# A hybrid decoder layer on eight cores: the next group's Q/K projection and rope moved into the current group's last tile

## The chip, the cores and the metric

One Trainium2 chip, eight cores, one launch. Each core works on its own 2048 prompt tokens (and a halo of 128 tokens before them) and on its own 16 of the 128 sample sequences; nothing is exchanged between cores. The metric is the time on the device of the slowest core, in microseconds (us). TensorE does the matrix products, VectorE (DVE) and ScalarE (ACT) the elementwise work and the evictions of PSUM, GpSimd (POOL) small statistics, residual adds and copies, and SyncE (SP) issues most transfers. Each engine runs its own instructions in program order and waits at semaphores for the others.

## The reference

For each token x of 1024 channels:

- h = RMSNorm(x); one projection [q | k | v | u] = h @ w_in gives 8 query heads and 2 key/value heads of 64 channels, and 512 pooling channels u.
- q and k are rotated (rope); attention is causal in a sliding window of 128 tokens, with a learned sink logit per head.
- u goes through trailing means over 2, 4, 8 and 16 positions (one length for each of four channel groups), minus the token itself, and a linear map per group.
- mix = concat(RMSNorm(attn), RMSNorm(pool)) @ w_out, and x += RMSNorm(mix).
- Then an MLP with squared ReLU (1024 to 4096 and back), and a gated embedding term.

The 16384 prompt tokens attend to themselves; the 128 sample sequences of 8 tokens attend to a given state of 128 keys and values. Rotated keys, values and the last u of both are outputs too.

## The kernel before

A core has 16 prompt tiles of 128 tokens and one sample tile. Phase A (attention, pooling, mix) runs over five groups, `groups = [[0..4],[5..8],[9..12],[13..16],[17]]`, where tile 0 is the halo and 17 is the sample tile. After a barrier on all engines phase B (MLP and gate) runs over the same tiles. The change is in phase A alone.

A small scheduler (`Sched`) records every operation with the buffers that it reads and writes, in the order in which the Python code calls it, and turns dependences between engines into semaphore waits. The order of the calls is therefore the order on each engine. Dependences are by buffer name: `hT`, `qT`, `kT`, `vE`, `ubuf` and `tmpA` are one name each, and each of the eight PSUM banks is one.

One group goes like this:

- **A1** (for each token block): ScalarE squares x (L564), GpSimd makes the reciprocal root (`rstd_op`, L203 and L205), VectorE scales x into `xn` (`A1s`, L571), TensorE transposes `xn` into bank 7 (L214), VectorE evicts it with the gain into `hT` (`transposes8`, L220). A1 of the next group is spread over the tiles of the current one: `A1a`, `A1s` and `A1b` for one block in each tile.
- **A2, Q and K**: three pairs of chunks (two of q, one of k), each chunk eight matmuls into one of banks 0 to 3 (`proj_chunk`, L537); for each pair six VectorE instructions of `rope_pair` (L516 to L522) read the two banks and write `qT` or `kT`. The tables come from `rope_tables_split`, whose three parts run in tiles 0 to 2 of the group before.
- **A2, u and v**: four chunks of u into banks 4 to 7, evicted by ScalarE into `ubuf` (L693); `A3` makes the window sums on VectorE (L597, L605) into `rT`; then v (L704) into banks 0 and 1, evicted into `vE` (L708).
- **The tile loop** over the group's four tiles: `S2pool` (L773, bank 6), `S2stats` (squares on ScalarE, `rstd_op`), `S3add` of the tile before (GpSimd, L821, x += tmpA), the attention `S1` of the next tile, `S2cat` (ScalarE, L789 and L791), `S2b` (transposes of `cat`, and `catT` evicted by VectorE, L220), then `S3`: the mix (L804) into banks 2 and 3 for even and 4 and 5 for odd tiles, a square of it on ScalarE (L810), `rstd_op`, and two VectorE instructions (L815) that read the mix's banks and write `tmpA`. In the last tile there is no next attention.
- At the group's end four GpSimd copies (L860 to L865) carry the last block of `kT` and `vE` and the last 16 columns of `ubuf` to the halo place of the next group.
- In the sample group GpSimd makes the window sums, and behind them it issues the four loads of the state keys (`build_state_kT`), which TensorE transposes and ScalarE evicts.

The order in one tile is, cut short:

```
S2pool(ti); S2stats(ti)
S3add(*pend)                      # the tile before
nh = A1a(gi + 1, nxt[ti])
S1(ti + 1, ...) with S2cat(ti) inside,   or S2cat(ti) in the last tile
S2b(ti, t)
A1s(nh)
S2norm(ti + 1)                    # not in the last tile
S3(ti, t)
A1b(nh)
rparts[ti]()                      # rope tables, tiles 0 to 2
```

Of the kernel before, what the change touches and what calls it, by code (L numbers as in the profile page):

```python
# [101 lines left out]
def build_nc():  # L102
# [76 lines left out]
    def POOL(fn, r=(), w=()):  # L179
        return S.add("pool", fn, r, w)  # L180
# [59 lines left out]
    qT = sb("qT", [128, 4, 512], BF16)  # L240
    kT = sb("kT", [128, 2, 640], BF16)
    kf = sb("kf", [128, 2, 128])
    vE = sb("vE", [128, 5, 2, 65], BF16)
    vf = sb("vf", [128, 128])
    ubuf = sb("ubuf", [128, 4, 528])
    sA = sb("sA", [128, 528])
# [41 lines left out]
    for si, lo in enumerate((0, 1)):  # L288
        DVE(lambda e, si=si, lo=lo: e.tensor_scalar(
            out=mbias[:, si, :].rearrange("k (p x) -> k p x", p=2),  # L290
# [220 lines left out]
    def rope_pair(bankA, bankB, ccol, n, dstA, dstB, dres, f32dst=None):  # L511
        Cc = cosT[:, ccol:ccol + n]
        Sc = sinT[:, ccol:ccol + n]
        A = ps[:, bankA, 0:n]
        B = ps[:, bankB, 0:n]
        DVE(lambda e: e.tensor_tensor(out=rt[0][:, 0:n], in0=A, in1=Cc, op=ALU.mult), r=[("ps", bankA), "cosT"], w=["rt0"])  # L516
        DVE(lambda e: e.tensor_tensor(out=rt[1][:, 0:n], in0=B, in1=Sc, op=ALU.mult), r=[("ps", bankB), "sinT"], w=["rt1"])
        DVE(lambda e: e.tensor_tensor(out=rt[2][:, 0:n], in0=B, in1=Cc, op=ALU.mult), r=[("ps", bankB), "cosT"], w=["rt2"])
        DVE(lambda e: e.tensor_tensor(out=rt[3][:, 0:n], in0=A, in1=Sc, op=ALU.mult), r=[("ps", bankA), "sinT"], w=["rt3"])
        DVE(lambda e: e.tensor_tensor(out=dstA, in0=rt[0][:, 0:n], in1=rt[1][:, 0:n], op=ALU.subtract),  # L520
            r=["rt0", "rt1"], w=[dres])
        DVE(lambda e: e.tensor_tensor(out=dstB, in0=rt[2][:, 0:n], in1=rt[3][:, 0:n], op=ALU.add),  # L522
            r=["rt2", "rt3"], w=[dres])
        if f32dst is not None:
            off = f32dst
            POOL(lambda e: e.tensor_tensor(out=kf[:, 0, :], in0=rt[0][:, off:off + 128], in1=rt[1][:, off:off + 128],
                                           op=ALU.subtract), r=["rt0", "rt1"], w=["kf"])
            POOL(lambda e: e.tensor_tensor(out=kf[:, 1, :], in0=rt[2][:, off:off + 128], in1=rt[3][:, off:off + 128],
                                           op=ALU.add), r=["rt2", "rt3"], w=["kf"])
# [3 lines left out]
    def proj_chunk(bank, chunk, c0, n):  # L533
        def f(e):
            last = None
            for k in range(8):
                last = e.matmul(ps[:, bank, 0:n], lhsT=wi[:, k, chunk * 128:(chunk + 1) * 128], rhs=hT[:, k, c0:c0 + n],  # L537
                                start=(k == 0), stop=(k == 7))
            return last
        PE(f, r=WI_ALL + ["hT"], w=[("ps", bank)])  # L540
# [16 lines left out]
    def A1a(gi, t):  # L557
        tiles = groups[gi]
        real = [t_ for t_ in tiles if t_ != 0]
        xt = tmpA[:] if t == 0 else xall[:, t - 1, :]  # L560
        xres = "tmpA" if t == 0 else ("x", t - 1)
        blk = 0 if t == 0 else (real.index(t) + 1)
        s0 = stat_slot(1)
        ACT(lambda e, xt=xt, s0=s0: e.activation(out=junk[:], in_=xt, func=AF.Square, accum_out=stat[:, s0:s0 + 1]),  # L564
            r=[xres], w=["junk", ("st", s0)])
        rstd_op(stat[:, s0:s0 + 1], 1, D, stat[:, s0:s0 + 1], [("st", s0)], [("st", s0)])
        return (blk, xt, xres, s0)

    def A1s(h):
        blk, xt, xres, s0 = h  # L570
        DVE(lambda e, xt=xt, s0=s0: e.tensor_scalar(out=xn[:], in0=xt, scalar1=stat[:, s0:s0 + 1], scalar2=None,  # L571
                                                    op0=ALU.mult), r=[xres, ("st", s0)], w=["xn0"])

    def A1b(h):
        blk = h[0]
        transposes8(xn, "xn0", 7, hT[:, :, blk * 128:(blk + 1) * 128], "hT", gain_ap=gcol[:, 0:8].unsqueeze(2))

    def A1(gi):
        for t in groups[gi]:
            h = A1a(gi, t)  # L580
            A1s(h)
            A1b(h)

    def A3(gi, tiles, real, ntr, sample, n):
# [38 lines left out]
        else:  # L623
# [25 lines left out]
            for b in range(16):  # L649
                DMA_SP(uout_s[b, 7:15, :], uo[b * 8:(b + 1) * 8, :], "d_uos", r=["tmpA"], w=[("uout_s", b)])  # L650

    A1(0)
    for gi, tiles in enumerate(groups):
        sample = (gi == 4)
# [7 lines left out]
            kv_segs = [(0, 128, 0), (128, 512, 128)]  # L662
        else:
            kv_segs = [(128, ntr * 128, 128)]
        pair_i = 0
        for (ca, cb_, dest, di) in PAIRS:
            if dest == "q":
                c0, n, tc0 = 128, ntr * 128, 128
            else:
                c0, n, tc0 = c_lo, ncols, tabcol  # L670
            segs = [(c0, n, tc0)] if dest == "q" else kv_segs
            for (sc0, sn, stc) in segs:
                bA = 2 * (pair_i % 2)
                pair_i += 1
                proj_chunk(bA, ca, sc0, sn)
                proj_chunk(bA + 1, cb_, sc0, sn)
                if dest == "q":
                    rope_pair(bA, bA + 1, stc, sn, qT[:, di, 0:sn], qT[:, di + 1, 0:sn], "qT")
                else:
                    f32off = None  # L680
                    if (gi == 3 and sc0 == 128) or sample:
                        f32off = (sn - 128)
                    rope_pair(bA, bA + 1, stc, sn, kT[:, 0, sc0:sc0 + sn], kT[:, 1, sc0:sc0 + sn], "kT", f32dst=f32off)
        for g in range(4):
            for (sc0, sn, _stc) in kv_segs:
                ub = 4 + g
# [80 lines left out]
        def S2pool(ti):  # L767
            qcol = ti * 128

            def fpool(e, qcol=qcol):  # L770
                last = None
                for g in range(4):
                    last = e.matmul(ps[:, 6, g * 128:(g + 1) * 128], lhsT=rT[:, g, qcol:qcol + 128], rhs=pw[:, g, :],  # L773
                                    start=(g == 0), stop=(g == 3), skip_group_check=True)
                return last
            PE(fpool, r=["rT", "pw"], w=[("ps", 6)])
# [10 lines left out]
        def S2cat(ti):  # L787
            s0 = s2slot[ti]
            ACT(lambda e, s0=s0: e.activation(out=cat[:, 0:512], in_=attn_f[:], func=AF.Copy, scale=stat[:, s0:s0 + 1]),  # L789
                r=["attn_f", ("st", s0)], w=["cat"])  # L790
            ACT(lambda e, s0=s0: e.activation(out=cat[:, 512:1024], in_=ps[:, 6, :], func=AF.Copy,  # L791
                                              scale=stat[:, s0 + 1:s0 + 2]), r=[("ps", 6), ("st", s0)], w=["cat"])

        def S2b(ti, t):
            transposes8(cat, "cat", 7, catT[:], "catT", gain_ap=gcol[:, 16:24].unsqueeze(2))
# [30 lines left out]
        nxt = groups[gi + 1] if gi + 1 < len(groups) else []  # L826
        pend = None
        rparts = rope_tables_split(nxt[0] * 128, len(nxt) * 128, 128) if nxt else []
        for ti, t in enumerate(real):
            S2pool(ti)  # L830
            S2stats(ti)
            if pend is not None:
                S3add(*pend)
                pend = None
            nh = A1a(gi + 1, nxt[ti]) if ti < len(nxt) else None
            if ti + 1 < ntr:
                S1(ti + 1, real[ti + 1], hook=lambda rd, r, ti=ti: S2cat(ti) if (rd == 0 and r == 1) else None)
            else:
                S2cat(ti)
            S2b(ti, t)  # L840
            if nh is not None:
                A1s(nh)
            if ti + 1 < ntr:
                S2norm(ti + 1)
            S3(ti, t)
            pend = (ti, t)
            if nh is not None:
                A1b(nh)
            if rparts and ti < 3:
                rparts[ti]()  # L850
            if ti == 0 and gi == 0:
                load_spool()
            if ti == 0 and gi == 1:
                late_loads()
        if pend is not None:
            S3add(*pend)
        S.mark("g%d_A4" % gi)
        if gi < 3:
            lastb = ntr
            POOL(lambda e, lastb=lastb: e.tensor_copy(out=kT[:, :, 0:128], in_=kT[:, :, lastb * 128:(lastb + 1) * 128]),  # L860
                 r=["kT"], w=["kT"])
            POOL(lambda e, lastb=lastb: e.tensor_copy(out=vE[:, 0, :, :], in_=vE[:, lastb, :, :]), r=["vE"], w=["vE"])
            POOL(lambda e, n=n: e.tensor_copy(out=sA[:, 0:64].rearrange("c (g t) -> c g t", g=4),
                                              in_=ubuf[:, :, n:n + 16]), r=["ubuf"], w=["sA"])
            POOL(lambda e: e.tensor_copy(out=ubuf[:, :, 0:16], in_=sA[:, 0:64].rearrange("c (g t) -> c g t", g=4)),  # L865
                 r=["sA"], w=["ubuf"])

    issue_conv(16)
    S.mark("phaseA")
# [427 lines left out]
```

How the kernel before makes its waits and increments, by code:

```python
        def emit(engname, eng):  # L1149
            for op in S.ops:
                if op["eng"] != engname:
                    continue
                for (k, v) in op["waits"]:
                    eng.wait_ge(sems[k], v)
                if op["fn"] is None:
                    continue
                inst = op["fn"](eng)
                if op["sig"]:
                    inst.then_inc(sems[op["semkey"]], 16 if op["dma"] is not None else 1)
            if engname == "sp":
                for k, v in final_waits.items():
                    eng.wait_ge(sems[k], v)
```

## Time and profile before

| | us |
|---|---|
| runs | 1339.61 and 1446.69, median 1393.15 |
| profiled execution | 1339.25 |
| its span, slowest core (core 4) | 1337.7 |
| spans of the other cores | 1330.1 to 1337.6 |
| TensorE matmul busy | 1010.1 (76%) |
| VectorE busy | 446.0 (33%) |
| ScalarE busy | 373.9 (28%) |
| GpSimd busy | 217.5 (16%) |

The span runs from the first to the last instruction of the core; the profiled execution's own time holds a little more than it. Busy time is the sum of an engine's instructions; matmuls overlap in their pipeline, so TensorE's is an upper measure. The mean granted TensorE clock of the cores is 0.828 to 0.834 of full speed, and the medians of the two halves of the chip are 1334.6 and 1334.5 us. Phase A takes the first half of the span and phase B the second.

### The profile page before, as it was taken

How to read it: one execution, taken by the hardware profiler on the slowest of the kernel's cores; microseconds unless marked ns; L12 is line 12 of the kernel's file. 1: busy time of each engine (PE TensorE's matmuls, PEld its weight loads, DVE VectorE, ACT ScalarE, POOL GpSimd, SP SyncE). 2: the span in 40 equal slices, each digit the busy share in tenths (PEclk: the TensorE clock that was granted, in tenths of full speed). 3: DMA queues.
4: the chain of work that ended last, by engine and by line, in shares of the span. 5: the costliest groups of instructions: out<-in, count | busy, mean ns of one | idle time of the engine just before them, and what ended most of it. 6: DMA issues, size and time to landing. Idle time of an engine off the chain costs nothing.

```text
span 1337.7 us, 16315 instructions; the slowest of 8 cores (1330.1 to 1337.7 us)
## 1 busy us (share of the span) xinstructions
PE 1010.1 (76%) x5588; PEld 507.4 (38%) x5588; DVE 446.0 (33%) x702; ACT 373.9 (28%) x712; POOL 217.5 (16%) x321
## 2 busy tenths in 40 slices
PE   0176758758767664696599879989799879997894
PEld 0143424424433333363244434444344434444552
DVE  0444436446445242001322243331432133413412
ACT  0213423332341431432232133310332124303212
POOL 3100320231231124000202011111012011201202
PEclk9996668668678576555699889999899889998997
DMA  9942272832441350200754323543135332543570
GB/s 190 231 104 33 39 106 32 91 46 32 46 50 23 48 64 10 35 1 1 174 190 152 122 95 96 160 161 121 37 134 190 119 127 85 205 164 126 178 251 32
DMA packets 47597, 137.12 MB, mean 103 GB/s; under 512 B 8045, under 2 KB 27373, under 8 KB 37228
## 3 DMA queue, kind: packets, MB, share of 16 engines
q1 hardware_dynamic: 19884, 108.29, 24.1%
q0 software_dynamic: 27632, 27.79, 16.8%
q8 instruction: 46, 0.75, 0.2%
q14 instruction: 35, 0.29, 0.1%
HBM read 154.39 MB, written 28.44 MB: 137 GB/s over the span
## 4 chain that ended last, share of the span: by engine, by line
PE 65%; DVE 12%; issue 8%; ACT 6%; DMA 5%; POOL 2%; SPq 1%; DVEq 0%; POOLq 0%; ACTq 0%
PE ps L1026 18%; PE ps L996 16%; PE ps L804 8%; PE ps L537 6%; PE ps L1070 5%; PE ps L447 3%; PE ps L453 3%; DMA ang<-pos 2%; PE ps L456 2%; PE ps L214 2%; DVE catT L220 2%; DVE ffbuf L1043 2%; PE ps L488 2%; DVE hT L952 1%; DVE sA L597 1%
## 5 line engine op out<-in xcount | busy, mean ns | idle before, releaser
L996 PE MATMUL ps<-hT,ring 128*128 128x512 bf16 (+2 forms) x1280 | 256.1, 361 | 39.3 <-ACT hr L1001 32.3
L1026 PE MATMUL ps<-ring,h1T 128*128 128x512 bf16 x1088 | 244.2, 387 | 0.6 <-DMA ring<-scr_dn 0.6
L996 PEld LDWEIGHTS ps<-hT,ring 128*128 128x128 bf16 x1280 | 128.0, 101 | 162.5 <-issue 57.7
L1026 PEld LDWEIGHTS ps<-ring,h1T 128*128 128x128 bf16 x1088 | 107.7, 99 | 134.1 <-issue 12.0
L1003 DVE TENSOR_TENSOR h1T<-hr 128x512 bf16<-128x512 bf16 (+2 forms) x160 | 86.3, 547 | 168.6 <-ACT hr L1001 168.4
L1001 ACT ACTIVATE hr<-ps 128x512 bf16<-128x512 f32 (+2 forms) x160 | 84.5, 533 | 180.5 <-PE ps L996 152.0
L804 PE MATMUL ps<-wo,catT 128*128 128x512 bf16 x272 | 102.1, 557 | 29.5 <-DVE catT L220 25.3
L203 POOL TENSOR_SCALAR stat<-stat 128x1 f32<-128x1 f32 (+1 forms) x86 | 19.0, 220 | 565.7 <-ACT junk L783 246.0
L537 PE MATMUL ps<-hT,wi 128*128 128x512 bf16 (+1 forms) x448 | 88.1, 363 | 24.3 <-DVE hT L220 16.2
L1035 DVE COPY ffbuf<-ps 128x512 f32<-128x512 f32 x34 | 23.5, 692 | 212.3 <-ACT junk L1033 212.3
L214 PE MATMUL ps<-ident_b,xn 128*128 128x128 bf16 x280 | 24.6, 239 | 75.8 <-POOL stat L203 53.6
L1092 POOL TENSOR_TENSOR xall<-xall,ffbuf 128x1024 f32<-128x1024 f32 x17 | 40.1, 2362 | 250.0 <-DVE ffbuf L1088 154.8
L1033 ACT ACTIVATE junk<-ps 128x512 bf16<-128x512 f32 x34 | 20.3, 598 | 205.8 <-PE ps L1026 204.7
L461 ACT ACTIVATE PT<-ps 128x512 bf16<-128x512 f32 x100 | 57.5, 594 | 55.1 <-PE ps L456 53.8
L804 PEld LDWEIGHTS ps<-wo,catT 128*128 128x128 bf16 x272 | 35.0, 133 | 92.7 <-issue 88.0
L537 PEld LDWEIGHTS ps<-hT,wi 128*128 128x128 bf16 x448 | 41.9, 106 | 69.4 <-issue 37.4
L1070 PE MATMUL ps<-wg,hT 128*128 128x512 bf16 x272 | 66.3, 388 | 0.0
L815 DVE SCALAR_TENSOR_TENSOR tmpA<-ps,stat,gtab 128x512 f32<-128x512 f32 x34 | 25.5, 751 | 118.6 <-POOL stat L205 116.4
L205 POOL TENSOR_TENSOR stat<-stat,neghalf 128x1 f32<-128x1 f32 (+1 forms) x86 | 59.0, 686 | 13.1 <-POOL stat L203 0.5
L810 ACT ACTIVATE junk<-ps 128x1024 bf16<-128x1024 f32 x17 | 17.4, 1025 | 155.6 <-PE ps L804 155.6
L447 PE MATMUL ps<-mbias,ident_b 128*128 128x512 bf16 x64 | 31.2, 487 | 34.0 <-ACT PT L461 25.6
L214 PEld LDWEIGHTS ps<-ident_b,xn 128*128 128x128 bf16 x280 | 20.4, 107 | 83.1 <-issue 78.3
(171 smaller groups left out, 1154.6 us busy)
## 6 DMA issues: line engine op xcount, KB each, us to landing
ring<-scr_up SPq DMA_DIRECT2D x40, 1024.0 KB, 6.0
ring<-scr_dn SPq DMA_DIRECT2D x40, 1024.0 KB, 5.9
xall<-xin SPq DMA_DIRECT2D x17, 512.0 KB, 20.8
y<-xall SPq DMA_DIRECT2D x17, 512.0 KB, 3.0
scr_up<-w_up POOLq DMA_DIRECT2D x8, 1024.0 KB, 14.8
scr_dn<-w_down POOLq DMA_DIRECT2D x8, 1024.0 KB, 12.3
wi<-w_in POOLq DMA_DIRECT2D x8, 352.0 KB, 19.9
wo<-w_out POOLq DMA_DIRECT2D x2, 1024.0 KB, 45.5
```

The lines of the kernel that those rows point to most:

```text
L205: POOL(lambda e: e.tensor_tensor(out=out_ap, in0=out_ap, in1=neghalf[:, 0:n], op=ALU.pow), r=list(wres) + ["neghalf"], w=wres)
L214: last = e.transpose(out=bt[:, k * 128:(k + 1) * 128], in_=src_bf[:, k * 128:(k + 1) * 128], identity=ident_b[:])
L447: e.matmul(ps[:, sbk, :], lhsT=ident_b[:], rhs=pe_mask, start=True, stop=False, skip_group_check=True)
L453: e.matmul(o, lhsT=blk[0](r), rhs=qT[32 * r:32 * r + 32, 2 * p, qcol:qcol + 128], start=first, stop=False, tile_position=(32 * r, 0), skip ...
L461: ACT(lambda e, sbk=sbk, pt=pt: e.activation(out=pt, in_=ps[:, sbk, :], func=AF.Exp, scale=0.125), r=[("ps", sbk)], w=[("PT", set_i, r)])
L537: last = e.matmul(ps[:, bank, 0:n], lhsT=wi[:, k, chunk * 128:(chunk + 1) * 128], rhs=hT[:, k, c0:c0 + n], start=(k == 0), stop=(k == 7))
L804: last = e.matmul(ps[:, ob0 + n_, :], lhsT=catT[:, k, :], rhs=wo[:, k, n_ * 512:(n_ + 1) * 512], start=(k == 0), stop=(k == 7))
L996: last = e.matmul(ps[:, bank, 0:N], lhsT=buf[:, k, mi * 128:(mi + 1) * 128], rhs=hT2[:, k, 0:N], start=(k == 0), stop=(k == 7))
L1001: ACT(lambda e, bank=bank, hrt=hrt, N=N: e.activation(out=hrt[:, 0:N], in_=ps[:, bank, 0:N], func=AF.Relu), r=[("ps", bank)], w=[("hr", m ...
L1003: DVE(lambda e, m=m, hrt=hrt, N=N: e.tensor_tensor(out=h1T[:, m, 0:N], in0=hrt[:, 0:N], in1=hrt[:, 0:N], op=ALU.mult), r=[("hr", m % 2)], ...
L1026: last = e.matmul(ps[:, ti, :], lhsT=h1T[:, cb * 8 + ci, ti * 128:(ti + 1) * 128], rhs=buf[:, ci, :], start=(cb == 0 and ci == 0), stop=(c ...
L1070: e.matmul(ps[:, gb + n_, :], lhsT=hT3[:, k, ti * 128:(ti + 1) * 128], rhs=wg[:, k, n_ * 512:(n_ + 1) * 512], start=(k == 0), stop=False)
```

## The change

A new function `A2qk(gj)` holds the Q/K projection and rope of group `gj`, as it stood at the group's start, and `carry_halo` holds the four copies. Group 0 still calls `A2qk` at its start. For every later group it is called inside the last tile of the group before, between `S2cat` and `S2b`, with `carry_halo` ahead of it. A1 of the next group's last block has its square, scale and statistics (`A1a`, `A1s`) moved to the end of the tile before the last, and its transposes and eviction (`A1b`) ahead of `carry_halo`. u, A3 and v stay at the group's start. From group 3 to the sample group there is one block, whose A1 runs in tile 0 as before.

```
+    def A2qk(gj):
+        tiles_ = groups[gj]
+        ntr_ = len([t_ for t_ in tiles_ if t_ != 0])
+        sample_ = (gj == 4)
+        kv_segs_ = [(0, 128, 0), (128, 512, 128)] if gj == 0 else [(128, ntr_ * 128, 128)]
+        pair_i = 0
+        for (ca, cb_, dest, di) in PAIRS:
+            segs = [(128, ntr_ * 128, 128)] if dest == "q" else kv_segs_
+            for (sc0, sn, stc) in segs:
+                bA = 2 * (pair_i % 2)
+                pair_i += 1
+                proj_chunk(bA, ca, sc0, sn)
+                proj_chunk(bA + 1, cb_, sc0, sn)
+                if dest == "q":
+                    rope_pair(bA, bA + 1, stc, sn, qT[:, di, 0:sn], qT[:, di + 1, 0:sn], "qT")
+                else:
+                    f32off = None
+                    if (gj == 3 and sc0 == 128) or sample_:
+                        f32off = (sn - 128)
+                    rope_pair(bA, bA + 1, stc, sn, kT[:, 0, sc0:sc0 + sn], kT[:, 1, sc0:sc0 + sn], "kT", f32dst=f32off)
+
+    def carry_halo(gi, ntr, n):
+        lastb = ntr
+        POOL(lambda e, lastb=lastb: e.tensor_copy(out=kT[:, :, 0:128], in_=kT[:, :, lastb * 128:(lastb + 1) * 128]),
+             r=["kT"], w=["kT"])
+        POOL(lambda e, lastb=lastb: e.tensor_copy(out=vE[:, 0, :, :], in_=vE[:, lastb, :, :]), r=["vE"], w=["vE"])
+        POOL(lambda e, n=n: e.tensor_copy(out=sA[:, 0:64].rearrange("c (g t) -> c g t", g=4),
+                                          in_=ubuf[:, :, n:n + 16]), r=["ubuf"], w=["sA"])
+        POOL(lambda e: e.tensor_copy(out=ubuf[:, :, 0:16], in_=sA[:, 0:64].rearrange("c (g t) -> c g t", g=4)),
+             r=["sA"], w=["ubuf"])
...
-        pair_i = 0
-        for (ca, cb_, dest, di) in PAIRS:
...
+        if gi == 0:
+            A2qk(0)
...
+        L = ntr - 1
+        nh_last = None
         for ti, t in enumerate(real):
+            last_it = (ti == L and bool(nxt))
             S2pool(ti)
             S2stats(ti)
             if pend is not None:
                 S3add(*pend)
                 pend = None
-            nh = A1a(gi + 1, nxt[ti]) if ti < len(nxt) else None
+            nh = A1a(gi + 1, nxt[ti]) if (ti < len(nxt) and not (ti == L and L > 0)) else None
             if ti + 1 < ntr:
                 S1(ti + 1, real[ti + 1], hook=lambda rd, r, ti=ti: S2cat(ti) if (rd == 0 and r == 1) else None)
             else:
                 S2cat(ti)
+            if last_it:
+                if nh is not None:
+                    A1s(nh)
+                    A1b(nh)
+                    nh = None
+                if nh_last is not None:
+                    A1b(nh_last)
+                if gi < 3:
+                    carry_halo(gi, ntr, n)
+                A2qk(gi + 1)
             S2b(ti, t)
...
             if nh is not None:
                 A1b(nh)
+            if ti == L - 1 and L < len(nxt):
+                nh_last = A1a(gi + 1, nxt[L])
+                A1s(nh_last)
             if rparts and ti < 3:
                 rparts[ti]()
...
-        if gi < 3:
...
```

## Rows read from the trace of the kernel before

**Rows 1.** Groups by line: operation, count, busy us and mean ns, idle before, releasers.
```profile
L804 PE MATMUL ps<-wo,catT 128*128 128x512 bf16 x272 | 102.1, 557 | 29.5 <-DVE catT L220 25.3 <-DVE stat L500 4.2
L537 PE MATMUL ps<-hT,wi 128*128 128x512 bf16 (+1 forms) x448 | 88.1, 363 | 24.3 <-DVE hT L220 16.2 <-DVE rt L519 5.4 <-ACT ubuf L689 2.7
```

**Rows 2.** Chain of waits, 174 to 232 us: start us, us, what.
```profile
196.93 19.43 PE ps L537 x80
...
216.50 0.61 ACT ubuf L693
...
227.52 0.06 DVE rT L605
...
228.36 0.58 PE ps L773 x4
```

**Rows 3.** Timeline of TensorE, seam 0 to 1: start, us, operation, idle before, releaser.
```profile
182.86 1.01 PE L214 MATMUL ps<-ident_b,cat 128*128 128x128 bf16 x8 [7.51 <-ACT cat L791]
185.35 6.27 PE L804 MATMUL ps<-wo,catT 128*128 128x512 bf16 x16 [1.48 <-DVE catT L220]
...
216.19 1.06 PE L704 MATMUL ps<-wi,hT 128*128 128x128 bf16 x16
```

**Rows 4.** Timeline of VectorE, the same seam.
```profile
178.58 1.22 DVE L220 TENSOR_TENSOR hT<-ps,gcol 128x1024 bf16<-128x1024 bf16 x1
183.98 1.23 DVE L220 TENSOR_TENSOR catT<-ps,gcol 128x1024 bf16<-128x1024 bf16 x1 [4.18 <-PE ps L214]
185.12 0.74 DVE L571 TENSOR_SCALAR xn<-xall,stat 128x1024 bf16<-128x1024 f32 x1
194.05 1.61 DVE L815 SCALAR_TENSOR_TENSOR tmpA<-ps,stat,gtab 128x512 f32<-128x512 f32 x2 [8.19 <-POOL stat L205]
...
213.41 0.69 DVE L522 TENSOR_TENSOR kT<-rt 128x512 bf16<-128x512 f32 x1
```

**Rows 5.** Timeline of ScalarE and GpSimd, the same seam.
```profile
179.95 1.06 ACT L564 ACTIVATE junk<-xall 128x1024 bf16<-128x1024 f32 x1
180.97 2.35 POOL L821 TENSOR_TENSOR xall<-xall,tmpA 128x1024 f32<-128x1024 f32 x1
...
198.09 0.40 POOL L860 COPY kT<-kT 128x256 bf16<-128x256 bf16 x1
...
199.03 0.24 POOL L865 COPY ubuf<-sA 128x64 f32<-128x64 f32 x1
```

**Rows 6.** Windows: length, busy us of PE, PEld, DVE, ACT, POOL; PEclk; DMA.
```profile
185.35:191.60 6.25, 6.25 (x19) 2.30 (x20) 0.51 (x1) 0.00 (x0) 0.00 (x0) 0.57 0.60 123
...
196.93:200.50 3.57, 3.57 (x9) 1.28 (x10) 0.00 (x0) 0.00 (x0) 3.08 (x6) 0.50 0.02 5
...
209.50:216.20 6.70, 6.70 (x33) 3.02 (x32) 4.39 (x7) 1.80 (x3) 0.00 (x0) 1.00 0.25 40
...
517.69:520.29 2.60, 2.60 (x31) 2.60 (x32) 2.39 (x5) 0.28 (x1) 1.35 (x1) 0.64 0.00 0
```

**Rows 7.** Timeline of three engines at seam 3 to 4.
```profile
498.75 1.61 DVE L815 SCALAR_TENSOR_TENSOR tmpA<-ps,stat,gtab 128x512 f32<-128x512 f32 x2 [6.08 <-POOL stat L205]
...
502.02 2.34 POOL L821 TENSOR_TENSOR xall<-xall,tmpA 128x1024 f32<-128x1024 f32 x1
...
512.36 1.95 PE L537 MATMUL ps<-hT,wi 128*128 128x128 bf16 x32
...
516.47 0.28 DVE L516 TENSOR_TENSOR rt<-ps,cosT 128x128 f32<-128x128 f32 x1
...
517.46 1.74 DVE L520 TENSOR_TENSOR qT<-rt 128x128 bf16<-128x128 f32 x1
517.69 2.60 PE L537 MATMUL ps<-hT,wi 128*128 128x128 bf16 x29 [3.39 <-DVE rt L519]
...
522.48 0.51 DVE L522 TENSOR_TENSOR kT<-rt 128x128 bf16<-128x128 f32 x1
...
522.78 0.36 POOL L625 COPY us<-ubuf 128x128 f32<-128x128 f32 x1
```

More of the change, by code:

```diff
@@ L664, in build_nc @@
             kv_segs = [(128, ntr * 128, 128)]
-        pair_i = 0
-        for (ca, cb_, dest, di) in PAIRS:
[L667 to L683, printed above, removed]
+        if gi == 0:
+            A2qk(0)
         for g in range(4):
@@ L857, in build_nc @@
         S.mark("g%d_A4" % gi)
-        if gi < 3:
[L859 to L866, printed above, removed]
     issue_conv(16)
```

## The prediction

> **What bounds the kernel now.** On the page TensorE is busy for 76% of the span, more than twice any other engine, so the question is where it idles. The groups by line name the idle time near this change: 24.3 us before the projection L537, mostly on hT, and 29.5 us before the mix L804, nearly all on catT [rows 1]. The changed code stands at four seams: groups 0→1, 1→2 and 2→3 with 512 new tokens, and 3→4 with 128. I worked on the first; the pattern of its rows stands three times.
>
> The chain of waits from 196.93 us says what to measure at a seam [rows 2]. All 80 projection matmuls are on it, then the last eviction of u (L693), then A3's adds on VectorE up to rT, and then the next pooling matmul, L773. So **the end of the u projection** is what the next group waits for, whatever else is earlier. Before, u ends where L704 starts, at 216.19 [rows 3].
>
> TensorE's own rows at the seam show two holes: 7.51 us until cat is there, and from the mix's end at 185.35+6.27=191.62 to 196.93, but for eight transposes, until hT of the last block is there [rows 2, 3]. The diff puts the Q/K projection into the first and takes away the cause of the second.
>
> **The change, wide seams (three of them).** Each step follows its queue.
>
> 1. *Last block's A1 moved forward.* Its square (L564, 1.06 us), which stood behind the statistics on ScalarE, now stands ahead of them, so cat comes some 1.2 us later, under the projection: nothing. Its xn (L571, 0.74 us) now follows hT of block 2, which ends at 178.58+1.22=179.80; so xn is there at 180.5 [rows 4, 5]. The transposes of it start at once, hT's eviction starts 1.12 us after them (as catT's does: 182.86 to 183.98) and takes 1.22 us. With the 0.14 us from catT's end (183.98+1.23) to L804's start, the projection starts at 180.55+1.12+1.22+0.14=183.0 [rows 3, 4]. That is 13.9 us earlier than 196.93, but it is also the moment at which cat used to be ready (182.86). **The first hole is not filled; it is split** by eight transposes.
>
> 2. *Q/K burst on TensorE, ropes on VectorE.* The last rope instruction ended at 213.41+0.69=214.10, 17.17 us after the projection's start [rows 2, 4]. TensorE issues the 48 matmuls sooner: eight in 3.57 us, and 40 at (216.19-196.93-3.57)/72=0.218 us, 12.3 us [rows 2, 3, 6]. The five us between were hidden by u and v; now catT's eviction stands behind all 18 rope instructions on VectorE, which is in order, and the mix behind catT on TensorE. So ropes end at 200.2, catT at 201.4, and the mix starts at 201.5 instead of 185.35, after some 5.4 us in which TensorE waits behind the cat transposes.
>
> 3. *The next wait.* u's first chunk goes to bank 4. Tile 3's mix uses banks 4 and 5 (ob0 = 2+2*(3%2)). So u waits for the first L815, which ends at 194.05+0.75, near half of its pair's 1.61 us, with some 0.1 us to start: 9.55 us after the mix began [rows 3, 4]. hT used to hold the projection until 196.93, 11.6 us after the mix; this wait is 2 us shorter, not gone. u starts at 211.05.
>
> 4. *u itself.* 32 matmuls at 0.218 us are 7.0 us; with a start like the present projection's they are 3.57+24*0.218=8.8 us. Which? The mix runs mostly at the lower level (granted 0.57, between 1.2 and 2.4 GHz), and the nearest row for a burst after a hole of this size, L537 at 517.69 after 3.39 us, was granted 0.64 for its 2.60 us [rows 6, 7]. I take the slow start: u ends at 219.85, **3.7 us later** than 216.19. Lower bound: full clock at once, +1.9 us.
>
> The Trainium skill (TensorE: Matmul & The Clock Gate, HAM oscillation) speaks against this edit: bursts with long waits between them each pay their way up to the full clock. By it the one warm-up becomes two, which is the +3.7; without it, +1.9. The 0.64 agrees.
>
> 5. *Halo copies.* From 198.09 to 199.27 now on GpSimd; they move to behind S3add of tile 2 (2.35 us), which starts about 182.2 when the statistics come 1.2 us later, and end near 186, before the first rope [rows 5]. kT's halo is written before K's rope at about 196. S3add of tile 3 and the next converting DMA keep their order behind them, off the path. No DMA is moved, and SP's queue is untouched. Were the copies on the path they would cost 1.2 us. At 2→3 the two kf instructions come earlier with the ropes; emit_kv_out reads kf long after.
>
> Sum for three wide seams: 3*3.7=+11 us; between 3*1.9=+5.7 and, with u all at the lower level (32 at twice 0.218 are 14 us), 3*8.9=+26.7.
>
> **The narrow seam, 3→4.** hT has been there since tile 0, so here the hole is truly used: 48 matmuls of 128 columns (32 took 1.95 us) run as soon as the pooling matmul is done, and only the ropes set the time [rows 7]. They start at L815's end, 498.75+1.61=500.36, and took 522.48+0.51-516.47=6.5 us before, in which one L520 took 1.74 us beside GpSimd's add. The add of tile 2 runs from 502.02 now, so I keep the 6.5. catT follows at 506.9 for 1.23 us, the mix at 508.25, u 9.55 us later at 517.8. 32 matmuls take 1.95 to 3.0 us, so u is evicted by 520.3 to 521.2. GpSimd is then still in S3add of tile 3: L815's pair starts 8.70 us after the mix and takes 1.61, to 518.56; the add of 2.34 us ends at 521.0. There the copy of u starts, which was at 522.78: **-1.8 us**; the state-key DMAs and their transposes follow that chain. Ends: -1.3 (u slow) and -3.3 (no L520 held up).
>
> The Trainium skill (SBUF — State Buffer, Who interferes with whom) has a VectorE instruction with two SBUF inputs wait until a GpSimd instruction that reads SBUF is done. By it the second L520, due near 502.9, waits until the add's end at 504.36, and the ropes end at 506.4 instead of 506.9; the sum would be half a us lower. The 1.74 us row agrees.
>
> **Sum.** +11-1.8=+9.2 us on the profiled execution's 1339.25 us: **1348 us**. Of the two runs shown, 1339.61 is this level; 1446.69, and with it the median 1393.15, no row here explains, and the forecast is on the level of the profile. Its own range, from u at full clock (+5.7-1.8) to no gain at the narrow seam and one us more at each wide one (+14), is 1343 to 1353.
>
> **The rivals.**
> - *The clock is held* (0.20). If the Q/K burst keeps the clock up across catT's wait, the mix takes 16*0.218=3.5 instead of 6.27 us and u starts at full: 1.9-2.8=-0.9 us a wide seam, 1339.25-2.7-1.8=1335 us. For: u was granted 1.00 at the burst's end [rows 6]. Against: the projection after the hole of 5 us was granted 0.50 for 3.57 us, and the new hole is longer.
> - *u all at the lower level* (0.07). +26.7-1.8=+25: 1364 us. For: the mix, 16 matmuls in a row, hardly rises (0.57). Against: eight matmuls were enough for the present projection.
> - *Both bursts stay low* (0.06), **slower by over 2%**. The projection cut in two never reaches the full clock: Q/K takes 48*0.44=21 instead of 12.3 us, which carries ropes and catT with it, and u 14: 8.7+8.9=17.6 us a seam, 1339.25+52.8-1.8=1390 us. It decides once a wide seam costs more than (26.8+1.8)/3=9.5 us. Against: the same eight matmuls.
> - *The edit does what it is written to do* (0.03): both holes of a wide seam close (7.5+5.3 us) and nothing opens. 3*12.8+1.8=40 us: 1299 us, faster by over 2%. Against: VectorE's order, step 2, and the bank, step 3.
>
> **How the numbers follow.** The forecast has 0.64. Two per cent, 26.8 us, is about what a measurement can tell from no change. Forecast, first and second rival lie within: 0.91; slower 0.06; faster 0.03. The range takes in the held clock at 1335 and a few us beyond the forecast's own end: 1333 to 1357.
>
> **What would show it.** In the changed kernel's profile the Q/K matmuls of seam 0→1 start some 8 us behind the pooling matmul; catT's eviction follows the last rope; L804 has 5 to 6 us of idle time before it, released by catT; L537 is split, and its second part waits 3 us for tmpA's L815. From the pooling matmul's end (182.86-7.51=175.35) to L704, 40.8 us become 44.5. A mix granted over 0.9 means the first rival; a u burst at 0.5 throughout the second. Wrong would be a u that starts right behind the mix, or a catT that comes ahead of the ropes.

## The result, and the profile after

The changed kernel takes 1344.71 us (median of 11 runs, 1343.83 to 1349.12); the kernel before, run beside it, 1339.03 us. The ratio is 1.0052, 95% interval 1.004 to 1.0063: **slower by half a per cent**, well clear of the measurement. (One of the ten runs of before, the 1446.69, fell into a disturbed state that the comparison leaves out; it alone had put the median of the two first runs at 1393.15.) The profiled execution took 1344.68 us, with a span of 1343.1 us on its slowest core, core 3.

In the changed kernel the mix is L818, its two VectorE readers L829, u's eviction L707, v L718, the pooling matmul L787 and the residual add L835. The groups by line of the kernel after show where TensorE idles now (columns as in [rows 1]):

```profile
L818 PE MATMUL ps<-wo,catT 128*128 128x512 bf16 x272 | 98.9, 543 | 43.0 <-DVE catT L220 38.8 <-DVE stat L500 4.2
...
L537 PE MATMUL ps<-hT,wi 128*128 128x512 bf16 (+1 forms) x448 | 92.6, 370 | 27.1 <-DVE tmpA L829 15.9 <-DVE hT L220 6.1 <-ACT ubuf L703 2.7
```

Against [rows 1], the wait for hT before the projection fell from 16.2 to 6.1 us, and two others grew: for catT before the mix from 25.3 to 38.8, and a new one for tmpA, 15.9 us.

TensorE's timeline at seam 0→1 of the kernel after, core 3, shows both (for [rows 3]):

```profile
181.60 1.01 PE L214 MATMUL ps<-ident_b,xn 128*128 128x128 bf16 x8 [5.25 <-DVE xn L571]
184.16 12.59 PE L537 MATMUL ps<-hT,wi 128*128 128x512 bf16 x48 [1.55 <-DVE hT L220]
196.59 0.61 PE L214 MATMUL ps<-ident_b,cat 128*128 128x128 bf16 x8
202.69 4.96 PE L818 MATMUL ps<-wo,catT 128*128 128x512 bf16 x16 [5.49 <-DVE catT L220]
210.97 8.75 PE L537 MATMUL ps<-hT,wi 128*128 128x512 bf16 x32 [3.33 <-DVE tmpA L829]
219.56 1.06 PE L718 MATMUL ps<-wi,hT 128*128 128x128 bf16 x16
```

From the pooling matmul's end (181.60-5.25=176.35) to v are 43.2 us; they were 40.8. The first hole is cut in two, not filled, and behind the Q/K burst stand a hole of 5.5 us and one of 3.3 us. The chain of waits of the kernel after names their causes (for [rows 2]):

```profile
200.71 0.06 DVE kT L522
...
201.32 1.23 DVE catT L220
...
202.69 4.97 PE ps L818 x16
...
210.07 0.76 DVE tmpA L829
...
210.97 8.77 PE ps L537 x32
...
219.88 0.61 ACT ubuf L707
```

The last rope, catT, the mix, the first reader of its banks, u: each step waits for the one before. Before, 80 projection matmuls stood here in one piece.

The windows of the kernel after, core 3, give the granted clock (columns as in [rows 6]): the mix of seam 0→1, the hole behind it, u, then u of seam 1→2 and the mix of seam 2→3.

```profile
202.69:207.65 4.96, 4.95 (x16) 1.77 (x16) 0.00 (x0) 0.00 (x0) 0.00 (x0) 0.72 0.00 0
207.65:210.97 3.32, 0.00 (x0) 0.03 (x1) 0.79 (x2) 1.11 (x2) 0.73 (x2) 1.00 0.00 0
210.97:219.56 8.59, 8.59 (x32) 3.56 (x33) 0.71 (x1) 1.79 (x3) 3.17 (x2) 0.80 0.28 30
...
320.11:327.01 6.90, 6.90 (x32) 3.13 (x33) 0.70 (x1) 1.79 (x3) 3.17 (x2) 1.00 0.09 9
417.92:424.40 6.48, 6.48 (x16) 2.19 (x16) 0.00 (x0) 0.00 (x0) 0.00 (x0) 0.54 0.00 0
```

The mix ran at 0.72 and 0.54 where [rows 6] had 0.57, and u once at 0.80 and once at 1.00.

The seams of all cores can be set side by side. The table has, as a mean over the eight cores and from the TensorE timeline of each, the time from the end of the last pooling matmul of a group to the first v of the next one; then the time from the sample group's v to phase B's first transpose, and phase B.

| us | seam 0→1 | 1→2 | 2→3 | 3→4 | sample group | phase B |
|---|---|---|---|---|---|---|
| before | 40.8 | 40.2 | 42.1 | 26.6 | 122.6 | 689.6 |
| after | 43.3 | 42.0 | 45.8 | 24.4 | 121.7 | 692.0 |
| cat first | 36.6 | 36.6 | 37.8 | 24.4 | 121.3 | 690.9 |
| u's banks | 38.3 | 39.6 | 40.7 | 22.9 | 122.9 | 691.4 |
| both | 31.5 | 32.7 | 32.9 | 23.0 | 122.7 | 691.6 |
| A1 alone | 34.0 | 33.6 | 35.3 | 26.6 | 122.5 | 689.7 |
| u's hole filled | 41.6 | 42.5 | 44.2 | 24.3 | 121.2 | 690.4 |
| catT's hole filled | 42.6 | 41.9 | 44.4 | 24.3 | 121.7 | 689.7 |
| both holes filled | 40.1 | 40.1 | 41.4 | 24.2 | 121.4 | 688.6 |

The wide seams lose 2.5+1.8+3.7=8.0 us, the narrow seam with what hangs on it wins 2.2+0.9=3.1. Phase B, whose code is the same, is 2.4 us longer; what lies between the seams is 0.8 us shorter. The lower rows are the experiments below; in "u's banks" cores 0 and 1 were granted 0.81 in the Q/K burst of seam 1→2 and took 41.6 us there, the other six 39.0.

### The profile page after: what moved, and what is told of

Its sections match the earlier page's. It is cut to its first block, busy times and chain, and to the rows that moved or that the text cites. A ratio compares the mean times of both kernels' runs of the same rounds, so it can differ in the third digit from the quotient of the medians.

```text
span 1343.1 us, 16316 instructions; the slowest of 8 cores (1336.5 to 1343.1 us)
## 1 busy us (share of the span) xinstructions
PE 1010.8 (75%) x5588; PEld 507.3 (38%) x5588; DVE 443.8 (33%) x702; ACT 373.3 (28%) x712; POOL 217.2 (16%) x321
## 4 chain that ended last, share of the span: by engine, by line
PE 65%; DVE 14%; issue 8%; ACT 5%; DMA 4%; POOL 3%; SPq 1%; DVEq 0%; POOLq 0%; ACTq 0%
PE ps L1047 18%; PE ps L1017 16%; PE ps L818 7%; PE ps L537 6%; PE ps L1091 5%; PE ps L447 2%; PE ps L453 2%; DMA ang<-pos 2%; PE ps L456 2%; PE ps L214 2%; DVE catT L220 2%; DVE ffbuf L1064 2%; PE ps L488 2%; DVE sA L597 1%; DVE hT L973 1%
## 5 line engine op out<-in xcount | busy, mean ns | idle before, releaser
L1017 PE MATMUL ps<-hT,ring 128*128 128x512 bf16 (+2 forms) x1280 | 256.6, 362 | 38.9 <-ACT hr L1022 32.9
L818 PE MATMUL ps<-wo,catT 128*128 128x512 bf16 x272 | 98.9, 543 | 43.0 <-DVE catT L220 38.8
L537 PE MATMUL ps<-hT,wi 128*128 128x512 bf16 (+1 forms) x448 | 92.6, 370 | 27.1 <-DVE tmpA L829 15.9
L203 POOL TENSOR_SCALAR stat<-stat 128x1 f32<-128x1 f32 (+1 forms) x86 | 18.5, 215 | 571.8 <-ACT junk L797 224.5
L1113 POOL TENSOR_TENSOR xall<-xall,ffbuf 128x1024 f32<-128x1024 f32 x17 | 40.1, 2362 | 249.2 <-DVE ffbuf L1109 153.8
L818 PEld LDWEIGHTS ps<-wo,catT 128*128 128x128 bf16 x272 | 34.2, 130 | 103.5 <-issue 96.8
L537 PEld LDWEIGHTS ps<-hT,wi 128*128 128x128 bf16 x448 | 42.1, 106 | 76.7 <-issue 47.6
L829 DVE SCALAR_TENSOR_TENSOR tmpA<-ps,stat,gtab 128x512 f32<-128x512 f32 x34 | 25.5, 751 | 117.3 <-POOL stat L205 115.1
## 6 DMA issues: line engine op xcount, KB each, us to landing
wi<-w_in POOLq DMA_DIRECT2D x8, 352.0 KB, 23.2
```

What stands on the lines that cost most here:

```text
L818: last = e.matmul(ps[:, ob0 + n_, :], lhsT=catT[:, k, :], rhs=wo[:, k, n_ * 512:(n_ + 1) * 512], start=(k == 0), stop=(k == 7))
L1017: last = e.matmul(ps[:, bank, 0:N], lhsT=buf[:, k, mi * 128:(mi + 1) * 128], rhs=hT2[:, k, 0:N], start=(k == 0), stop=(k == 7))
L1113: POOL(lambda e, t=t, thb=thb: e.tensor_tensor(out=xall[:, t, :], in0=xall[:, t, :], in1=thb, op=ALU.add), r=[("ff", ti), ("x", t)], w=[(" ...
```

## The experiments

All are timed against the kernel before in the same rounds. A sum over runs of different rounds is taken from the ratios, times 1339 us: the kernel after is then 7.0 us slower than before. Edits are to the changed kernel, but for the last. The theory is the forecast's: catT is late behind the ropes, u waits for the mix's bank, and the clock starts twice. Its rivals: the clock alone, VectorE as the bound, or a loss that is not at the seams.

**The narrow seam alone, and the wide seams alone.**

```
-            last_it = (ti == L and bool(nxt))
+            last_it = (ti == L and gi == 3)
...
-        if gi == 0:
-            A2qk(0)
+        if gi < 4:
+            A2qk(gi)
```

This is the narrow one; the wide one has `gi < 3` and `gi == 0 or gi == 4` there. In the narrow one A1 and the halo copies of the wide groups are back in their old places too.

> Only the narrow seam (group 3 to 4) keeps the moved projection and rope; the three wide seams are as before the change. If the narrow seam is worth what the trace after shows (the first copy of u comes 23.4 us behind the pooling matmul instead of 26.2), the time is 1339.0 - 2.8 = 1336.2 us. Rival: what is won there is lost again in the wait for the state keys' transfer behind it; then 1339.0.

> Only the three wide seams keep the change. If they hold the whole loss, as the forecast says (their lengths from the pooling matmul to v grew by 2.4, 1.5 and 3.7 us in the trace after), the time is 1339.0 + 7.6 = 1346.6 us, and more than after's 1344.7. Rival: the loss is not at the seams (start-up, transfers, the MLP phase): then it stays near 1345 and the narrow seam is worth nothing.

Measured: narrow alone 1337.29 us, ratio 0.9982 (0.9969 to 0.9995); wide alone 1348.09 us, ratio 1.0061 (1.004 to 1.0081). By the ratios the gain is 2.4 us and the loss 8.2, and they add up to the whole within their intervals. The loss comes with the change at the wide seams.

**cat first.** The transposes and the eviction of cat go ahead of the projection at the wide seams.

```
+                if gi < 3:
+                    S2b(ti, t)
                 A2qk(gi + 1)
-            S2b(ti, t)
+            if not (last_it and gi < 3):
+                S2b(ti, t)
```

> At the wide seams the transposes and the eviction of cat stand ahead of the projection and ropes; all else as after. Account of the forecast (catT late behind 18 ropes): the mix follows the Q/K burst directly, at 198.5 instead of 202.7 on the trace's time, at the full clock (3.5 us instead of 5.0), u starts at 205 instead of 211: 5.8 us less a seam, 7 with a warm u; 1344.7 - 3*5.8 = 1327 us, and 1323 with u warm. Rival, the clock: catT's place costs only the cold mix, 1.5 to 3 us a seam: 1338. Rival, the rope is the bound: L829 is then held behind the ropes and u starts as late as before: 1344.

Measured: 1323.07 us, ratio 0.9884 (0.9857 to 0.9911). Its TensorE timeline, slowest core:

```profile
185.40 1.01 PE L214 MATMUL ps<-ident_b,cat 128*128 128x128 bf16 x8 [2.53 <-ACT cat L805]
186.21 11.82 PE L537 MATMUL ps<-hT,wi 128*128 128x512 bf16 x48
197.87 3.62 PE L818 MATMUL ps<-wo,catT 128*128 128x512 bf16 x16
204.81 8.75 PE L537 MATMUL ps<-hT,wi 128*128 128x512 bf16 x32 [3.33 <-DVE tmpA L829]
```

catT's hole is gone and the mix runs at the full clock (3.62 us). u's wait and its slow start are as they were, 3.33 and 8.75 us. So 1323 came out by luck as the figure that was expected for a u at the full clock: u was slow, and the seams won 6.7, 5.4 and 8.0 us where 5.8 were expected. VectorE is not the bound here: its last rope of the seam starts at 201.99 and L829 only at 203.91, after an idle wait for GpSimd:

```profile
201.99 0.69 DVE L522 TENSOR_TENSOR kT<-rt 128x512 bf16<-128x512 f32 x1
203.91 1.60 DVE L829 SCALAR_TENSOR_TENSOR tmpA<-ps,stat,gtab 128x512 f32<-128x512 f32 x2 [1.22 <-POOL stat L205]
```

**u's banks.** The chunks of u begin in the banks that the mix does not use.

```
-                ub = 4 + g
+                ub = 4 + g if gi == 0 else (6, 7, 4, 5)[g]
```

> u's four chunks go to banks 6, 7, 4, 5 instead of 4, 5, 6, 7 in groups 1 to 4; all else as after. Account of the forecast (u waits for the mix's bank): u follows the mix with no hole, 3.3 us less at each wide seam, and u is at the full clock, 1.8 and 1.5 us less where it was not: 1344.7 - 13 = 1331.5 us; with u as cold as now 1334.8. At the narrow seam nothing: GpSimd's add is the gate. Rival: u is not the gate of the next group (v, the ropes or the attention are): 1344.7.

Measured: 1329.13 us, ratio 0.9932 (0.9907 to 0.9957). TensorE's timeline of core 4 (on its slowest core the 48 matmuls of the second seam took 14.39 us, at a granted clock of 0.81 for most of them):

```profile
202.22 4.95 PE L818 MATMUL ps<-wo,catT 128*128 128x512 bf16 x16 [5.49 <-DVE catT L220]
207.01 7.10 PE L537 MATMUL ps<-hT,wi 128*128 128x512 bf16 x32
```

u follows the mix at once and at the full clock, while the hole before the mix is as in the kernel after: the two waits are separate. At the narrow seam v comes 1.5 us earlier, but the sample group takes 1.2 us more: GpSimd's add stays the gate, as expected (the first copy of u comes 23.2 us behind the pooling matmul on core 4; in the kernel after it was 23.4).

**Both.**

> Both mends together: cat's transposes and eviction ahead of the projection and ropes at the wide seams, and u's chunks in banks 6, 7, 4, 5. If the two waits are separate terms, as the account says, they add up: u follows the mix at once and at the full clock, 3.3+1.8 us less a seam than with cat first alone (1323.1): 1323.1 - 15 = 1308 us, against 1339.2 of before. Rival: VectorE is the next bound (18 ropes, then L829, then A3's adds): u's third chunk then waits for its bank behind the ropes, and 1316 to 1320 is left.

Measured: 1312.38 us, ratio 0.9778 (0.9761 to 0.9794). This is a version that beats both kernels. Its timeline, slowest core:

```profile
181.84 1.01 PE L214 MATMUL ps<-ident_b,xn 128*128 128x128 bf16 x8 [5.25 <-DVE xn L571]
185.33 1.01 PE L214 MATMUL ps<-ident_b,cat 128*128 128x128 bf16 x8 [2.48 <-ACT cat L805]
186.13 11.73 PE L537 MATMUL ps<-hT,wi 128*128 128x512 bf16 x48
197.70 3.62 PE L818 MATMUL ps<-wo,catT 128*128 128x512 bf16 x16
201.15 7.10 PE L537 MATMUL ps<-hT,wi 128*128 128x512 bf16 x32
208.09 1.06 PE L718 MATMUL ps<-wi,hT 128*128 128x128 bf16 x16
```

96 matmuls in one piece; what is left of the seam's idle time is ahead of them (5.25 and 2.48 us, for xn and cat). By the ratios the two mends win 36.7 us of after's time together, 22.5 and 16.1 each alone; the second brings 14.2 on top of the first, where 15 were expected. At the three wide seams of the table they add up: 34.0 us against 20.1 and 12.5. The two waits are separate terms.

**A1 alone.** Of the change only A1's last block stays moved; Q/K and the halo copies go back to the group's start.

```
-        if gi == 0:
-            A2qk(0)
+        A2qk(gi)
...
-                if gi < 3:
-                    carry_halo(gi, ntr, n)
-                A2qk(gi + 1)
...
+        if gi < 3:
+            carry_halo(gi, ntr, n)
```

> Of the change only the A1 of the next group's last block stays moved forward; Q/K projection, ropes and halo copies are back at the group's start, at all four seams. Account: hT is there before the mix ends, so the projection follows the mix with no hole of 5.3 us and no second start of the clock, while the mix starts 1.3 us later, as cat does: 4.9 us less a wide seam than before, 1339.2 - 14.7 = 1324.5 us. So the moved projection would have turned a gain into the loss. Rival: the projection then waits at the banks or the ropes behind L829, and the time is that of before, 1339; or the moved projection is the useful part, and this is no better than after, 1344.7.

Measured: 1320.43 us, ratio 0.9844 (0.9825 to 0.9864). Its timeline, slowest core:

```profile
187.30 5.64 PE L817 MATMUL ps<-wo,catT 128*128 128x512 bf16 x16 [1.48 <-DVE catT L220]
192.78 17.45 PE L537 MATMUL ps<-hT,wi 128*128 128x512 bf16 x80
```

The projection follows the mix with no hole, and 17.45 us for 80 matmuls is the full clock from the first on. The wide seams win 6.8, 6.6 and 6.8 us on the kernel before, where 4.9 were expected. So the change holds a gain of 21 us (by the ratios), and moving Q/K and the halo copies on top of it, in the order that was chosen, costs 28.

**Filling u's hole, catT's hole, and both.** Matmuls whose result nothing reads keep TensorE busy while it waits: 7 in u's hole (the first call), 22 in catT's (the second).

```
+    def fill(bank, count):
+        def f(e):
+            last = None
+            for i in range(count):
+                last = e.matmul(ps[:, bank, :], lhsT=wi[:, i % 8, 0:128], rhs=hT[:, i % 8, 128:640], start=(i == 0),
+                                stop=(i == count - 1))
+            return last
+        PE(f, r=WI_ALL + ["hT"], w=[("ps", bank)])
...
         if gi == 0:
             A2qk(0)
+        elif gi < 4:
+            fill(6, 7)
...
             S2b(ti, t)
+            if last_it and gi < 3:
+                fill(6, 22)
```

> As after, with seven more matmuls of 512 columns, whose result nothing reads, between the last mix and u's projection of groups 1 to 3, in the hole in which TensorE waits for bank 4. They take 1.5 to 3.0 us, so u does not start later. If the hole is what brings u's clock down, u runs at the full level, 7.0 us instead of 8.75 and 8.5 at two of the three seams: 1344.7 - 3.3 = 1341.4 us. Rival: u's clock was set by the mix before it and the matmuls change nothing: 1344.7; or they take power or time and it is slower.

> As after, with 22 more matmuls of 512 columns, whose result nothing reads, behind the transposes of cat at the wide seams, in the 5.5 us in which TensorE waits for catT. At 0.218 us each they take 4.8 us. If that wait is what brings the mix's clock down, the mix takes 3.6 us instead of 5.0, 5.0 and 6.6: 1344.7 - 5.9 = 1339 us, and 1336 if u then also starts at the full clock. This is the first rival of the forecast (the clock is held), made true by force. If the clock falls nevertheless, the matmuls last over 5.5 us and the mix starts later: 1345 to 1350.

> As after, with both idle stretches of the wide seams filled: 22 matmuls behind the transposes of cat and seven ahead of u, whose results nothing reads. With the first fill alone the mix took 3.6 us but u then 8.4 to 10.0, so the seams stayed at 42.6, 41.9 and 44.4 us. If the clock is a term of its own beside the two waits, u now takes 7.0 us too and the seams are 43.3-1.4-1.8=40.1, 40.5 and 41.4 us: 1344.7 - 9 = 1335.5 us, the price that the forecast gave to its first rival (the clock is held). Rival: the 1.8 us that stay idle after the seven are enough for the clock to fall inside u: 1340 as with one fill.

Measured: u's hole 1339.56 us, ratio 0.9995 (0.9984 to 1.0006); catT's hole 1340.34 us, ratio 0.9999 (0.9987 to 1.0011); both 1333.26 us, ratio 0.9942 (0.9926 to 0.9959). Timelines of TensorE, first with u's hole filled:

```profile
208.77 1.67 PE L687 MATMUL ps<-hT,wi 128*128 128x512 bf16 x7
212.26 7.07 PE L537 MATMUL ps<-hT,wi 128*128 128x512 bf16 x32 [1.81 <-DVE tmpA L840]
```

then with catT's hole filled:

```profile
195.18 4.91 PE L687 MATMUL ps<-hT,wi 128*128 128x512 bf16 x22
200.83 3.61 PE L827 MATMUL ps<-wo,catT 128*128 128x512 bf16 x16 [0.74 <-DVE catT L220]
207.77 9.99 PE L537 MATMUL ps<-hT,wi 128*128 128x512 bf16 x32 [3.32 <-DVE tmpA L838]
```

and with both (core 5):

```profile
191.62 4.91 PE L687 MATMUL ps<-hT,wi 128*128 128x512 bf16 x22
197.26 3.61 PE L829 MATMUL ps<-wo,catT 128*128 128x512 bf16 x16 [0.74 <-DVE catT L220]
200.72 1.67 PE L687 MATMUL ps<-hT,wi 128*128 128x512 bf16 x7
204.20 7.07 PE L537 MATMUL ps<-hT,wi 128*128 128x512 bf16 x32 [1.81 <-DVE tmpA L840]
```

Each filled hole lets the burst behind it run at the full clock. With catT's alone filled, u lost most of what the mix won: it took 9.99 us against 8.75, so that seam 0→1 had 42.6 us for 43.3. At the three wide seams the fills win 2.2 (catT's) and 2.8 us (u's) alone and 9.5 together; only both together give the clock back there. The waits themselves are untouched (3.32 us for tmpA), so clock and waits are terms of their own: of the 34.0 us that the two mends win at these seams, 9.5 are to be had by the clock alone. In the whole time each fill wins more than at the seams: 7.1, 7.6 and 14.7 us by the ratios. The rest lies in the tile loops and in phase B, whose code is the same; no run tells why.

**u's banks in the kernel before.**

> The kernel before with u's chunks in banks 6, 7, 4, 5 and nothing else. Account: there u comes behind the Q/K projection, long after the mix's banks are read, so the banks cost nothing: no change, 1339 to 1340 us. Rival: the order of the banks is a gain by itself (by the evictions of u or the pooling in bank 6), and the 15 us of the same edit on after are not the wait that the change put there: 1325 to 1330.

Measured: 1340.5 us, ratio 0.9995 (0.9976 to 1.0014): no change that can be told. The wait for bank 4 was put there by the moved projection.

## Why the prediction was right and wrong

**Wrong** was its verdict. It gave 0.91 to no change that can be told, and the change is a loss that can. The step that failed is the one from the sum to the verdict: "Two per cent, 26.8 us, is about what a measurement can tell from no change". The interval of the ratio is a quarter of a per cent wide, 3 us, and +9 us was the prediction's own sum, against 7.0 measured. The two per cent hid what the sum said. That 9 and 7 lie so near is in part luck: by the table the seams alone are 4.9 us, and 2.4 us of the loss are phase B's, which the sum did not have.

**The mechanism held, step by step.** Step 1: the transposes of xn start 5.25 us and the projection 7.8 us behind the pooling matmul (183.0-175.35=7.65 forecast). Step 2: catT starts behind the last rope, and the mix 18.53 us after the projection (18.5 forecast), behind 5.49 us of idle time (5.4). Step 3: u starts 8.28 us after the mix, on a wait for tmpA, 3.33 us (3 forecast); the 9.55 us held the long mix. Step 5: the halo copies do not appear in the chain. "cat first" and "u's banks" show steps 2 and 3 as causes.

**The term that was mis-sized is the clock, in steps 3 and 4.** The sum has a mix of 6.27 us and "I take the slow start" for u at every seam: 3*3.7=11 us. Measured were 8.0. The mix took 4.96, 5.05 and 6.55 us on core 3, and u 8.75, 7.07 and 8.50. All three mixes began at 0.50; what differs is how soon the clock came back (windows of the kernel after, core 3, in the mixes of seams 0→1 and 2→3):

```profile
202.69:205.40 2.71, 2.71 (x7) 0.98 (x8) 0.00 (x0) 0.00 (x0) 0.00 (x0) 0.50 0.00 0
205.50:207.65 2.15, 2.14 (x10) 0.78 (x8) 0.00 (x0) 0.00 (x0) 0.00 (x0) 1.00 0.00 0
...
417.92:423.90 5.98, 5.98 (x15) 2.12 (x16) 0.00 (x0) 0.00 (x0) 0.00 (x0) 0.50 0.00 0
```

u began at 1.00 at two seams, fell to 0.50 inside the first of them and stayed at 1.00 in the second; at the third it began at 0.50. I took one pattern of the clock from one seam for all three. The Trainium skill (TensorE: Matmul & The Clock Gate, HAM oscillation) has each burst behind a long wait start at the low level again. The trace agrees for the three mixes, and for u at one seam of three. In the window rows of the result the clock is still at 1.00 in u's hole of seam 0→1 and is low inside the u that follows, and at the second seam the same hole costs nothing.

**The narrow seam** was to win 1.8 us and won 2.2 by v and 3.1 with the sample group; alone it won 2.4 us of the whole time, by its ratio. The projection begins in the hole as forecast (its second pair of chunks waits 2.15 us for the banks of tile 2's mix, at no cost), and the ropes with their one held-up L520 set the time. The timeline of the kernel after, three engines (for [rows 7]):

```profile
504.33 1.06 PE L537 MATMUL ps<-hT,wi 128*128 128x128 bf16 x16
...
509.96 2.35 POOL L835 TENSOR_TENSOR xall<-xall,tmpA 128x1024 f32<-128x1024 f32 x1
...
510.74 1.72 DVE L520 TENSOR_TENSOR qT<-rt 128x128 bf16<-128x128 f32 x1
...
514.58 1.21 DVE L220 TENSOR_TENSOR catT<-ps,gcol 128x1024 bf16<-128x1024 bf16 x1
515.93 5.30 PE L818 MATMUL ps<-wo,catT 128*128 128x512 bf16 x16 [3.19 <-DVE catT L220]
...
525.47 2.35 POOL L835 TENSOR_TENSOR xall<-xall,tmpA 128x1024 f32<-128x1024 f32 x1 [1.98 <-DVE tmpA L829]
...
527.92 0.29 POOL L625 COPY us<-ubuf 128x128 f32<-128x128 f32 x1
```

L520 ends at 512.46, 0.15 us behind the end of GpSimd's add (512.31). The Trainium skill (SBUF — State Buffer, Who interferes with whom) has a VectorE instruction with two SBUF inputs contend with a GpSimd instruction that reads SBUF. The trace agrees: this L520 took 1.72 us beside the add, the one before it 0.28. The first copy of u stands right behind GpSimd's second add, as the forecast said, 23.4 us after the pooling matmul; it was 26.2.

**What the prediction left out**: it costed A1's move at "nothing" and never asked what it wins alone. "A1 alone" shows -21 us. Had the two moves been summed apart, the sum would have said that the second undoes the first.

**The rivals.** "The clock is held" did not come by itself; made true with filled holes it took 1333.3 us, where the forecast had priced 1335. "u all at the lower level" and "both bursts stay low" are out: the Q/K burst was at 0.50 for 3.57 us and at 0.96 for the 9.02 us that were left of it. "The edit does what it is written to do" needed the order of "both", 1312 us; the 1299 counted the holes ahead of the burst as closed too, and they are not.

**Open**: phase B is 2.4 us longer in the kernel after, with the same code, and that is a third of the measured loss. In the other runs of the table it lies between 688.6 and 691.6 us; with the narrow seam alone it was 688.6, with the wide seams alone 692.1. It goes with the clock: over the eight cores of all twelve profiled runs, a core's phase B is the longer the lower its mean granted clock there (correlation -0.84, 4.5 us for 0.01). The means are 0.937 before and 0.934 after; by that line, an estimate, 1.6 of the 2.4 us go with the lower clock. Why it was lower no run shows.

## What to carry to other kernels

Before work is moved into a hole of one engine, list what stands behind it on every in-order engine that the work uses: here the ropes cost more on VectorE than the hole held on TensorE, and swapping two calls turned +0.5% into -1.2%. Then ask which buffer is busy at the new place; a burst should begin in the banks that the step before it did not write. And sum a change that has two moves as two sums.

## What was not expected of the hardware

Holding TensorE's clock through one wait moved the loss to the next burst: with catT's hole filled the mix was granted 1.00 and the u that followed 0.70, 9.99 us where it had been 8.75 (windows of that run, slowest core):

```profile
200.83:204.40 3.57, 3.57 (x16) 1.47 (x16) 0.00 (x0) 0.00 (x0) 0.00 (x0) 1.00 0.00 0
204.40:207.77 3.37, 0.05 (x1) 0.03 (x1) 0.79 (x2) 1.11 (x2) 0.73 (x2) 0.87 0.00 0
207.77:217.60 9.83, 9.83 (x33) 3.79 (x34) 0.71 (x1) 1.79 (x3) 3.16 (x2) 0.70 0.56 67
```

And in one execution the same mix behind the same 5.49 us of waiting took 4.96 us on core 3 and 6.56 on core 1. On core 3 it was granted 0.50 for its first 2.7 us, on core 1 for 5.9 (kernel after, seam 0→1, core 1, timeline and window):

```profile
199.50 6.56 PE L818 MATMUL ps<-wo,catT 128*128 128x512 bf16 x16 [5.49 <-DVE catT L220]
...
199.50:205.40 5.90, 5.90 (x14) 2.08 (x15) 0.00 (x0) 0.00 (x0) 0.00 (x0) 0.50 0.00 0
```
